# First norm of a two-block transformer kernel: other banks for the second and fourth turned tile, another order of the norms, the gain spread over 97 rows

**Profile.** One profiled execution on the slowest core, in us unless ns is written; L12 is line 12 of the kernel. 1 busy time (PEld: TensorE's weight loads), 2 busy tenths in 40 slices (PEclk: granted clock), 3 DMA queues, 4 the chain that ended last, 5 costly groups with the idle time before them and its releaser, 6 DMA issues.

```text
span 1222.4 us, 16118 instructions
## 1 busy us (share of the span) xinstructions
PE 1197.3 (98%) x6066; PEld 992.8 (81%) x6066; DVE 741.9 (61%) x1116; ACT 618.3 (51%) x1043; POOL 150.9 (12%) x233
## 2 busy tenths in 40 slices
PE   8999999999999999999999999999999999999997
PEld 6788888678888888888788788888898888888885
DVE  5556567754433465686277676345647758559478
ACT  5556686666332345532566455343356355454463
POOL 3023223420000010000033100010001010000011
PEclk9999999999999999999999999999999999999999
DMA  5422234214432434342112445321376464653732
GB/s 177 104 69 52 53 104 104 52 38 118 103 102 88 172 97 148 89 136 69 52 53 104 130 128 161 89 77 55 104 226 146 127 160 101 196 132 76 217 69 86
DMA packets 151738, 133.33 MB, mean 109 GB/s; under 512 B 5297, under 2 KB 124145, under 8 KB 151666
## 3 DMA queue, kind: packets, MB, share of 16 engines
q1 hardware_dynamic: 144688, 113.39, 31.2%
q0 software_dynamic: 3456, 12.58, 5.5%
q10 hardware_dynamic: 3522, 6.39, 1.6%
HBM read 115.55 MB, written 4.22 MB: 98 GB/s over the span
## 4 chain that ended last, share of the span: by engine, by line
PE 87%; DVE 7%; ACT 3%; DMA 1%; issue 1%; POOL 0%; SPq 0%; POOLq 0%; ACTq 0%; DVEq 0%
PE lin L919 23%; PE lin L921 22%; PE lin L920 22%; PE sc L921 2%; PE sc L920 2%; PE tr L1098 2%; PE sc L919 2%; DVE w_lo L2231 2%; DVE neg_max L2256 1%; PE sc L1108 1%; PE tr L921 1%; PE tr L920 1%; PE tr L919 1%; PE tr L1091 1%; PE sc L1110 1%
## 5 line engine op out<-in xcount | busy, mean ns | idle before, releaser
L919 PE MATMUL lin<-h_hi,w_hi 128*128 128x512 f32 (+1 forms) x824 | 317.7, 386 | 0.4 <-DVE v_hl L2310 0.4
L921 PE MATMUL lin<-h_hi,w_lo 128*128 128x512 f32 (+1 forms) x824 | 309.9, 376 | 0.0
L920 PE MATMUL lin<-h_lo,w_hi 128*128 128x512 f32 (+1 forms) x824 | 309.6, 376 | 0.0
L2231 DVE TENSOR_TENSOR w_lo<-w_raw,w_hi 128x1024 fp32r<-128x1024 f32 x160 | 195.7, 1226 | 152.7 <-ACT w_hi L1528 151.4
L1528 ACT ACTIVATE w_hi<-w_raw 128x1024 fp32r<-128x1024 f32 x162 | 170.6, 1055 | 142.5 <-PE lin L921 53.5
L919 PEld LDWEIGHTS lin<-h_hi,w_hi 128*128 128x128 f32 x824 | 155.7, 189 | 28.6 <-issue 1.0
L921 PEld LDWEIGHTS lin<-h_hi,w_lo 128*128 128x128 f32 x824 | 155.4, 189 | 28.6
L920 PEld LDWEIGHTS lin<-h_lo,w_hi 128*128 128x128 f32 x824 | 155.8, 189 | 24.9 <-issue 0.2
L2256 DVE TENSOR_REDUCE neg_max<-sc 128x1 f32<-128x128 f32 (+3 forms) x112 | 52.5, 479 | 68.8 <-PE sc L1110 52.9
L2231 DVE TENSOR_TENSOR u_lo<-u_raw,u_hi 128x256 fp32r<-128x256 f32 (+2 forms) x48 | 37.4, 778 | 70.8 <-ACT u_hi L2130 38.3
L919 PE MATMUL lin<-w_hi,h_hi 128*128 128x512 f32 x192 | 76.9, 401 | 1.5 <-DVE h_lo L2231 0.9
(11 more groups left out here) (364 smaller groups left out, 2334.2 us busy)
## 6 DMA issues: line engine op xcount, KB each, us to landing
w_raw<-in_w_in SPq DMA_DIRECT2D x74, 512.0 KB, 4.0
w_raw<-in_w_up SPq DMA_DIRECT2D x32, 512.0 KB, 4.3
wd_b<-in_w_down SPq DMA_DIRECT2D x24, 512.0 KB, 5.2
w_raw<-in_w_out SPq DMA_DIRECT2D x16, 512.0 KB, 3.6
w_raw<-in_w_xkv SPq DMA_DIRECT2D x16, 512.0 KB, 4.1
x_m<-in_x SPq DMA_DIRECT2D x8, 512.0 KB, 6.3
w_raw<-in_w_branch SPq DMA_DIRECT2D x8, 512.0 KB, 3.9
w_raw<-in_w_xq SPq DMA_DIRECT2D x8, 512.0 KB, 3.8
```

What stands on the lines that cost most here:

```text
L919: pe.matmul(o, lh, rh, start=start, stop=False)
L920: pe.matmul(o, lh, rl, start=False, stop=False)
L921: return pe.matmul(o, ll, rh, start=False, stop=stop)
L2231: return dve.tensor_tensor(out, x, as_f32(hi), ALU.subtract)
```

**Timings so far.**

| what | us |
|---|---|
| median of 3 runs | 1224.0 |
| lowest and highest run | 1223.95, 1224.47 |
| the profiled execution, own time | 1224.16 |
| its span in the trace | 1222.4 |
| PE busy | 1197.3 (98%) |
| DVE busy | 741.9 (61%) |
| ACT busy | 618.3 (51%) |
| POOL busy | 150.9 (12%) |

**Reference program.**

```python
def rms_norm(x, g, eps):
    xf = x.astype(jnp.float32)
    y = xf * lax.rsqrt(jnp.mean(xf * xf, axis=-1, keepdims=True) + eps)
    return (y * g.astype(jnp.float32)).astype(x.dtype)

# in the first block
h = rms_norm(x, g_pre[l], NORM_EPS)
proj = jnp.einsum('bsd,dn->bsn', h, w_in[l])
# ... two attentions, gates, then the second block with its own attentions and a wide MLP
```

**Change tried.** Tile 1's two halves are turned into the banks `lin[2]` and `lin[3]`, and tile 3's into the two banks `sc`; tiles 0 and 2 stay in `tr`. In the first norm a turn waits for a bank's earlier rests only for tile 2. The norms of tiles 2 and 3 each follow their own variance on VectorE, where both variances came first. The gain row is loaded into partition 96, VectorE writes zeros into partitions 0 to 95, and the spreading matmuls take 97 rows instead of one.

```diff
+        def turned_bank(r):
+
+            t, half = divmod(r - R0["norm1"], 2)
+            return {1: lin[:, 2 + half, :], 3: sc[:, half, :]}.get(t, tr[:, r % 2, :])
...
                     r = R0[name] + 2 * t + half
-                    if r >= 2:
+                    if name != "norm1":
                         pe.wait_ge(tr_lo, r - 1)
+                    elif t == 2:
+                        pe.wait_ge(tr_lo, r - 3)
                     for b in range(4):
                         c = P * (4 * half + b)
-                        mm = pe.transpose(tr[:, r % 2, P * b:P * b + P], src[:, c:c + P], ident[:, :])
+                        mm = pe.transpose(turned_bank(r)[:, P * b:P * b + P], src[:, c:c + P], ident[:, :])
...
             pe.wait_ge(gain_in[0], 16)
+            pe.wait_ge(gain_rows, 1)
             for j in range(2):
-                mm = pe.matmul(sc[:, j, :], ones[0:1, :], B["gain"][0:1, 0, T * j:T * j + T], start=True, stop=True)
+                mm = pe.matmul(sc[:, j, :], ones[0:97, :], B["gain"][0:97, 0, T * j:T * j + T], start=True, stop=True)
...
-                act.activation(out, tr[:, r % 2, :].rearrange("p (b c) -> p b c", b=4), ACT.Copy).then_inc(tr_hi, 1)
+                act.activation(out, turned_bank(r).rearrange("p (b c) -> p b c", b=4), ACT.Copy).then_inc(tr_hi, 1)
...
-            load(B["gain"][0:1, 0, :], a["g_pre"][0:1, :] if len(a["g_pre"].shape) == 2 else
+            load(B["gain"][96:97, 0, :], a["g_pre"][0:1, :] if len(a["g_pre"].shape) == 2 else
...
-                    dve.tensor_tensor(lo[:, k, c], tr[:, r % 2, :].rearrange("p (b c) -> p b c", b=4),
+                    dve.tensor_tensor(lo[:, k, c], turned_bank(r).rearrange("p (b c) -> p b c", b=4),
                                       as_f32(hi[:, k, c]), ALU.subtract).then_inc(tr_lo, 1)
...
+            dve.memset(B["gain"][0:96, 0, :], 0.0).then_inc(gain_rows, 1)
             dve.wait_ge(consts_made, 1)
...
             for t in range(2, 4):
                 x_variance(t)
-            for t in range(2, 4):
                 x_norm(t)
```

More of the change, by code:

```diff
@@ L458, in two_blocks_kernel @@
         ones_made = sem("ones_made")
+        gain_rows = sem("gain_rows")
         gain_spread = sem("gain_spread")
```

**Predicted.** TensorE sets the pace overall but waits in the first 26 us; an earlier start, tile two's unblocked turn (1.86 us) and faster first products (0.6 to 0.7) sum to 2.5 us, less 0.2: 1221.7 us, 8 in 10 between 1221.0 and 1223.2.

**Outcome.** About level: a run takes 0.33% less time than it did.

| what | us |
|---|---|
| changed kernel, median of 6 runs | 1219.41 (1218.84 to 1220.93) |
| kernel before, median of 6 runs | 1224.11 (1220.79 to 1224.55) |
| ratio of the two | 0.9967, 95% interval 0.9954 to 0.998 |
| the profiled execution, own time | 1219.16 |
| its span in the trace | 1217.4 |

The medians are 4.7 us apart, and the ratio puts the gain at 4.0 us (2.4 to 5.6). The forecast was 1221.7 us, a gain of 2.3.

The account below looks back on a forecast made before the run.

Parts of the forecast that it names:

- The start, forecast 2.5 us less 0.2: First 26 us: earlier norms and rests, an unblocked tile-two turn and faster first products save 2.5 us, less 0.2 for waits.
- The first norm starts at 6.63 with its root, but the rest of the weight half waits for its rounding until 9.6: Start: first norm at 6.63 instead of 7.66; weight half rounded no sooner than 9.59, its rest at 9.6 instead of 10.05.
- The clock rises during the 97-row spread, because so many rows count as full work: Gain spread: TensorE's clock rises some 1.5 matmuls in, likelier than not; spread ends near 6.4, first products advance by 0.23.
- Without the 97 rows the clock would rise no earlier, and only 1.0 us would be gained: Start, if the clock rises no earlier: two turns of 1.97 us from 9.00 end at 12.95; 1.0 us gained, 1223.0 us.
- The fourth norm behind a late root: Fourth norm: root only after third norm, TensorE waits longer than banks gave back, clock unchanged; 1224.6 us, slower 0.04.
- What is saved by 25 us arrives at the end unchanged: From the first 26 us to the end: not stated as a step; 2.5 less 0.2 us was the whole gain forecast.

**Why the prediction was right at the start and wrong at the end.**

The main cause of the measured gain, 4.0 us by the ratio (2.4 to 5.6) and 4.7 by the medians: in the traces of the two kernels 2.35 us are a shorter start, and most of the rest is a slow stretch of TensorE 450 us later, 1.55 us, that the trace of the kernel before has and that of the changed kernel has not. With the narrow gate matmuls of the second block widened to 128 rows, and nothing else changed, the kernel before took 1221.47 us instead of 1224.05; the changed kernel took 1219.13 instead of 1219.41.

- **The start, forecast 2.5 us less 0.2.** Right in size: the products of tile 3 start at 22.79 instead of 25.14, 2.35 us. The first product was put at 12.1 and came at 12.05; all products then advanced by 0.23 as was said.
- **The first norm starts at 6.63 with its root, but the rest of the weight half waits for its rounding until 9.6.** Both halves missed, and they cancelled. The norm started at 7.10, behind the second tile's variance on VectorE, and the two norms ended at 9.57; the weight half was rounded by 8.67 (7.61 + 1.06), as its data came earlier than before. So the rest followed the norms, at 9.57, and not the rounding. That the first product then came at 12.05 is partly luck.
- **The clock rises during the 97-row spread, because so many rows count as full work.** It did rise: the four records of the spread took 2.03 us instead of 3.72, so the spread ended at 5.74 and not near 6.4. No row gives the place of the rise, some 1.5 matmuls in; in six traces with 97 rows the spread took from 1.97 to 3.32. The rise alone does not show that the rows count: in two of four traces with one row the spread was as short, 2.09 and 2.13 us. What parts the two is the first turn behind it, 1.09 us in all six traces with 97 rows and 1.97 in all four with one.
- **Without the 97 rows the clock would rise no earlier, and only 1.0 us would be gained.** Wrong. With the gain spread from one row and the rest of the change kept, the start was 1.73 us shorter and the kernel took 1220.16. The clock rose in the second turn; the trace offers for it that the two turns now followed each other without a pause. The 97 rows alone were worth 1.6 us by the medians (0.1 to 2.3 by the ratio), but in the trace their start, 24.56, is no earlier than that of two traces with one row and the kernel before changed only far behind its start (24.36 and 24.55). With the 97 rows alone the clock rose early and fell again while TensorE waited for the rests of tile 0, and products until 16.1 us ran at 1.2 GHz. Banks and clock overlap here; they are not two terms to be added.
- **The fourth norm behind a late root.** It did not come: tile 3's turn ran from 18.49, right behind tile 2's, without a wait. The order of the norms was not tried by itself.
- **What is saved by 25 us arrives at the end unchanged.** This is the step that failed, and it was not even put as a step: the sum stopped at 25 us. In the trace the 2.35 us grew to 5.0. Behind two matmuls over 16 rows and one over 32 in the second block, TensorE's granted clock was 0.57 from 477 to 480 us in the kernel before, its products advanced by 0.43, and 1.55 us were lost; the changed kernel ran the same work at full clock. That low stretch stood in the trace of the kernel before the change, and a look at the clock over the whole span would have shown it.

The Trainium skill says, in "TensorE: Matmul & The Clock Gate", Part 1, that the gate watches activity in a window that runs freely and does not start with the kernel, so that the same kernel differs between executions. The runs agree: with the start of the kernel before, the one-row spread took 3.72 us in one trace and 2.13 and 2.09 in two others. With the gate matmuls of the changed kernel delayed to 473.9 us, seven of 12 executions took 1221.7 to 1222.4 us and five 1223.5 to 1224.0; with those matmuls over 128 rows none of 11 showed the lower mean clock of the five, 0.997. The Trainium skill says, in "TensorE: Matmul & The Clock Gate", Part 4, that the full clock does not engage for turns in transpose mode, as they do not count as busy in the same way. These traces do not bear it out as it stands: eight records of a turn took 1.09 us at the higher level and 1.97 at the lower, and in one trace with one row the clock rose within the second turn (1.97 us for the first, 1.59 for the second). Whether the turns or the plain matmuls before them brought that rise, one trace does not show.

What stays open: why the stretch seems to come in most executions of the kernel before (wide matmuls lower its median by 2.6 us) and seldom in the changed one (0.3 us). With the changed kernel's gate matmuls delayed to the same place, it came in five of 12, by their time and mean clock. Its place in time seems to play a part and does not decide it. The 2.6 us that wide matmuls gave the kernel before is also more than the 1.6 us between the two groups; its interval (1.0 to 3.2 by the ratio) holds both, and part of it can be the start, which in the trace with wide matmuls was 0.59 us shorter though nothing there was changed. For the same reason 2.35 us is the worth of the start between two executions and no constant: against the other two traces with the start of the kernel before it is 1.6 and 1.8.

**What to carry to other kernels.**

Read the granted clock over the whole span before summing a change at one end: a stretch below 1.00 far behind the change can come or go with it, and here that was worth 1.55 us in the traces beside the 2.35 of the start. Where a short run of matmuls over few rows stands in dense work, fill the rows with zeros: it cost nothing here (1219.13 us against 1219.41 in the changed kernel), and none of three traces with filled rows has the low stretch, where two of seven without have it. A wait between two small jobs of TensorE at the start can be paid twice, as the wait and in the clock: with the 97 rows alone TensorE was busy for 1.07 of 3 us between two turns, and the clock fell behind it.

**What the hardware showed that was not expected.**

- The clock differed with the rows of the work before. After the spread over one row the first turn ran at the lower level in all four traces (1.97 us), even in the two where the clock had risen during the spread; after 97 rows it ran at the higher level in all six (1.09 us). 1.91 us over 16 rows and then some over 32 stood before the fall near 476 us in two traces; in five others the clock stayed up behind the same work.
- The matmuls over 16 rows were no faster than over 128: 1.91 against 1.72 us for the same four records.
- The granted clock reads 1.00 over the first 15 us of the kernel before, where a turn took 1.97 us. In the trace of that kernel with wide gate matmuls the column shows the level for the same turn, which took 1.97 us there, too:

```profile
9.00:12.00 3.00, 1.82 (x9) 1.45 (x8) 2.97 (x4) 1.76 (x3) 0.00 (x0) 0.50 0.95 326
```

So at the start of a trace, the pace of equal matmuls tells the level where the column does not.
